# Expert selection, ranks and list products per token tile, in a hybrid state-space, attention and mixture-of-experts block

### Which function is being tuned?

```python
x = x + merged @ w_out
t = rms_norm(x, g_ffn)
g_logits = t @ w_group_router + b_group_router
g_sel = argmax(g_logits);  g_w = softmax(g_logits)[g_sel]
e_sel_logits = (einsum('td,gde->tge', t, w_expert_router) + b_expert_router)[g_sel]
top_v, top_i = top_k(e_sel_logits, 2);  top_w = softmax(top_v) * g_w
for grp in range(4):
    hid = silu(einsum('td,edf->tef', t, w_gate[grp])) * einsum('td,edf->tef', t, w_up[grp])
    y = y + einsum('tef,efd->td', hid * combine[:, grp, :, None], w_down[grp])
```

### What does the change do?

Selection is done in four parts, one for each token tile, between the parts of the output projection. The last half of the projection (tile 3, half 1) is cut into three pieces with routing, turns and ranks between them, so that `LATE` has a new order. `first_best` takes three operations, not five; the gathered group is got by adding -3e38 to the others; one-hot rows of 32 are made at once from the index. The reciprocal square root takes two operations for each of its three steps, not three. Each tile's rank is a product of its own, and the list product is added up tile by tile in one bank. ScalarE takes the squares of tile 3 in two halves and the exponentials tile by tile. The router's weights are loaded with the rows dealt as `(k p)`, with a second copy `g2b` of the gain in that order, and the turns read neighbouring columns.

```diff
-LATE = (("o", 0), ("o", 1), ("turn", 0), ("o", 2), ("route", 0), ("turn", 1), ("o", 3), ("route", 1),
-        ("turn", 2), ("o2", 3), ("route", 2), ("turn", 3), ("route", 3))
+LATE = (("o", 0), ("o", 1), ("turn", 0), ("o", 2), ("route", 0), ("turn", 1), ("o", 3, 0), ("rank", 0), ("turn", 2),
+        ("route", 1), ("last", 0, 2), ("turn", 3, 0), ("last", 2, 4), ("rank", 1), ("route", 2), ("last", 4, 8),
+        ("rank", 2), ("list", 0), ("list", 1), ("turn", 3, 1), ("list", 2), ("route", 3), ("rank", 3), ("list", 3))
...
             act.wait_ge(mg_done, KD)
-            for tt in range(TT):
-                read_out(act, ("o", tt, 1))
-                act.activation(junk, xr[:, tt, :], ACT.Square, accum_out=small[:, 24 + tt:25 + tt]).then_inc(ssq2_done, 1)
+            def squares(tt, half):
+                read_out(act, ("o", tt, half or 0))
+                cols = slice(0, D) if half is None else slice(half * 512, (half + 1) * 512)
+                if half is None:
+                    read_out(act, ("o", tt, 1))
+                at = tt if half in (None, 0) else TT
+                act.activation(oe[:, 0 if half is None else 1, cols], xr[:, tt, cols], ACT.Square,
+                               accum_out=small[:, 24 + at:25 + at]).then_inc(ssq2_done, 1)
+            def turned(tt):
                 b, n = of[("hT", tt, 1)]
                 act.wait_ge(full[b], n + 1)
                 act.activation(hT[:, 4:8, tt * P:(tt + 1) * P], pb[b][:, :].rearrange("p (k t) -> p k t", t=P),
                                ACT.Copy).then_inc(free[b], 1)
+            def normed(tt):
                 act.wait_ge(rstd2_done, tt + 1)
                 if tt >= 2:
                     act.wait_ge(row_out[tt % 2], 16)
...
                 act.wait_ge(xs2_done, tt + 1)
                 act.dma_start(hrow[tt * P:(tt + 1) * P, :], xs[:, tt % 2, :]).then_inc(row_out[tt % 2], 16)
-            act.wait_ge(dexp_in, 1)
-            act.activation(gtm, gtm, ACT.Exp)
-            act.activation(st4[6], st4[6], ACT.Exp).then_inc(dexp_out, 1)
+            def exps_of(tt):
+                act.wait_ge(dexp_in, tt + 1)
+                act.activation(gtm[:, tt, :], gtm[:, tt, :], ACT.Exp, accum_out=col[16 + tt])
+                act.activation(col[8 + tt], col[8 + tt], ACT.Exp).then_inc(dexp_out, 1)
+            squares(0, None)
+            turned(0)
+            normed(0)
+            squares(1, None)
+            turned(1)
+            exps_of(0)
+            normed(1)
+            squares(2, None)
+            squares(3, 0)
+            turned(2)
+            exps_of(1)
+            normed(2)
+            exps_of(2)
+            squares(3, 1)
+            turned(3)
+            normed(3)
+            exps_of(3)
...
             def rms(tt):
+                v, y, t = small[:, 40 + tt:41 + tt], small[:, 32 + tt:33 + tt], small[:, 44 + tt:45 + tt]
                 dve.wait_ge(ssq2_done, tt + 1)
-                v = small[:, 40 + tt:41 + tt]
                 link(dve.tensor_scalar(v, small[:, 24 + tt:25 + tt], 1.0 / D, EPS, ALU.mult, ALU.add))
-                rsqrt(small[:, 32 + tt:33 + tt], v, small[:, 44 + tt:45 + tt], rstd2_done)
+                if tt == TT - 1:
+                    dve.wait_ge(ssq2_done, TT + 1)
+                    link(dve.scalar_tensor_tensor(v, small[:, 24 + TT:25 + TT], 1.0 / D, v, ALU.mult, ALU.add))
+                mark(dve.tensor_scalar(y.bitcast(I32), v.bitcast(I32), -0.5, 1597463007.0, ALU.mult, ALU.add))
+                link(dve.tensor_scalar(v, v, -0.5, None, ALU.mult))
+                for n in range(3):
+                    link(dve.tensor_scalar(t, y, y, v, ALU.mult, ALU.mult))
+                    ins = dve.tensor_scalar(y, t, 1.5, y, ALU.add, ALU.mult)
+                    if n == 2:
+                        ins.then_inc(rstd2_done, 1)
+                    else:
+                        link(ins)
...
+            i4n, i32n = cst[:, C_N32:C_N32 + NGRP], cst[:, C_N32:C_Q]
+            def first_best(v, tmp, iota, best, at):
+                link(dve.tensor_reduce(best, v, AX.X, ALU.max))
+                link(dve.scalar_tensor_tensor(tmp, v, best, iota, ALU.is_equal, ALU.mult))
+                link(dve.tensor_reduce(at, tmp, AX.X, ALU.min))
+            def select(tt):
+                logits(tt)
+                read_out(dve, ("logit", tt))
+                gl, el = lg[:, tt, 0:NGRP], lg[:, tt, NGRP:NR]
+                g_best, g_at, first_value, first_at, second_at = (col[n] for n in range(5))
+                second = col[8 + tt]
+                first_best(gl, one4, i4n, g_best, g_at)
+                mark(dve.tensor_scalar(gtm[:, tt, :], gl, g_best, None, ALU.subtract))
+                link(dve.tensor_scalar(pen, i4n, g_at, -3e38, ALU.not_equal, ALU.mult))
+                link(dve.tensor_tensor(elm.rearrange("p (g e) -> p g e", e=EPG), el.rearrange("p (g e) -> p g e", e=EPG),
+                                       pen.unsqueeze(2).broadcast_to([P, NGRP, EPG]), ALU.add))
+                first_best(elm, first_of, i32n, first_value, first_at)
+                link(dve.tensor_scalar(ohe[:, tt, 0, :], i32n, first_at, None, ALU.is_equal))
+                link(dve.scalar_tensor_tensor(elm, ohe[:, tt, 0, :], -3e38, elm, ALU.mult, ALU.add))
+                first_best(elm, first_of, i32n, second, second_at)
+                mark(dve.tensor_scalar(ohe[:, tt, 1, :], i32n, second_at, None, ALU.is_equal))
+                order.wait()
+                dve.tensor_tensor(both[:, tt, :], ohe[:, tt, 0, :], ohe[:, tt, 1, :], ALU.add).then_inc(both_done, 1)
+                dve.tensor_tensor(second, second, first_value, ALU.subtract).then_inc(dexp_in, 1)
+                mark(dve.tensor_tensor(note[:, :, tt, 0:2, :], ohe[:, tt].unsqueeze(2).broadcast_to([P, 2, 2, NE]),
+                                       rec[:, tt, :, 0:2].unsqueeze(3).broadcast_to([P, 2, 2, NE]), ALU.mult))
+            def spot_of(tt):
+                src = filled(dve, ("rank", tt))
+                link(dve.tensor_tensor(ranked, ohe[:, tt], src[:, 0:NE].unsqueeze(1).broadcast_to([P, 2, NE]), ALU.mult))
+                dve.tensor_reduce(place[:, :, tt], ranked, AX.X, ALU.add).then_inc(free[4], 1)
+                read_out(dve, ("rank", tt))
+                mark(dve.tensor_tensor(spot[:, :, tt, :], tpos[:, 0:ROWS].unsqueeze(1).broadcast_to([P, 2, ROWS]),
+                                       place[:, :, tt].unsqueeze(2).broadcast_to([P, 2, ROWS]), ALU.is_equal))
+                dve.wait_ge(dexp_out, tt + 1)
+                second, total = col[8 + tt], col[16 + tt]
+                link(dve.tensor_scalar(col[24 + tt], second, 1.0, total, ALU.add, ALU.mult))
+                link(dve.reciprocal(rec[:, tt, 0, 2:3], col[24 + tt]))
+                link(dve.tensor_scalar(rec[:, tt, 1, 2:3], rec[:, tt, 0, 2:3], second, None, ALU.mult))
+                dve.tensor_tensor(note[:, :, tt, 2, :], ohe[:, tt],
+                                  rec[:, tt, :, 2:3].broadcast_to([P, 2, NE]), ALU.mult).then_inc(spot_done, 1)
             residual(0)
             residual(1)
+            mark(dve.tensor_copy(rec, cst[:, C_REC:C_N32].rearrange("p (t c f) -> p t c f", c=2, f=3)))
             rms(0)
             stream_out(0)
             residual(2)
             rms(1)
-            logits(0)
+            select(0)
             stream_out(1)
             residual(3, (0,))
             rms(2)
-            logits(1)
+            spot_of(0)
             stream_out(2)
+            select(1)
+            stream_out(3)
+            spot_of(1)
+            select(2)
             residual(3, (1,))
-            logits(2)
-            stream_out(3)
+            spot_of(2)
             rms(3)
-            logits(3)
-            read_out(dve, ("logit", TT - 1))
-            def over(a, n):
-                return a.unsqueeze(2).broadcast_to([P, TT, n])
-            def first_best(v, one, tmp, iota, n, best, at):
-                link(dve.tensor_reduce(best, v, AX.X, ALU.max))
-                link(dve.tensor_tensor(one, v, over(best, n), ALU.is_equal))
-                link(dve.scalar_tensor_tensor(tmp, one, -64.0, iota.unsqueeze(1).broadcast_to([P, TT, n]),
-                                              ALU.mult, ALU.add))
-                link(dve.tensor_reduce(at, tmp, AX.X, ALU.min))
-                link(dve.tensor_tensor(one, tmp, over(at, n), ALU.is_equal))
-            i4, i8 = cst[:, C_I4:C_I4 + NGRP], cst[:, C_I8:C_I8 + EPG]
-            gl, el = lg[:, :, 0:NGRP], lg[:, :, NGRP:NR].rearrange("p t (g e) -> p t g e", e=EPG)
-            first_best(gl, goh, gtm, i4, NGRP, st4[0], st4[1])
-            link(dve.tensor_tensor(gtm, gl, over(st4[0], NGRP), ALU.subtract))
-            link(dve.tensor_tensor(gsel, el, goh.unsqueeze(3).broadcast_to([P, TT, NGRP, EPG]), ALU.mult))
-            link(dve.tensor_reduce(esel, gsel.rearrange("p t g e -> p t e g"), AX.X, ALU.add))
-            first_best(esel, oh[0], etm, i8, EPG, st4[2], st4[3])
```

(186 more changed lines are left out.)

3 lines of the change are left out of this document (1 added, 2 removed).

### What does the profiler show before the change?

One profiled execution on the slowest core, in us unless ns is written; L12 is line 12 of the kernel. 1 busy time (PEld: TensorE's weight loads), 2 busy tenths in 40 slices (PEclk: granted clock), 3 DMA queues, 4 the chain that ended last, 5 costly groups with the idle time before them and its releaser, 6 DMA issues.

```text
span 661.2 us, 8103 instructions
## 1 busy us (share of the span) xinstructions
PE 592.0 (90%) x3283; PEld 332.9 (50%) x3283; DVE 221.0 (33%) x544; ACT 121.6 (18%) x289; POOL 71.8 (11%) x87
## 2 busy tenths in 40 slices
PE   3999798999999999999999965999999787888774
PEld 2887246545555554444444644655555444445341
DVE  3649798820022221232202353121221111111117
ACT  2320374001633324100001220011111000001100
POOL 9300000400000000000000001011111111110115
PEclk9999899999999999999999975999999999988987
DMA  9928005892101121121595176799999999999976
GB/s 236 242 82 315 13 21 172 89 178 70 52 24 53 63 64 63 64 74 52 201 423 234 44 288 258 285 414 418 420 419 418 419 419 420 420 419 421 399 251 247
DMA packets 47036, 151.52 MB, mean 229 GB/s; under 512 B 6043, under 2 KB 24011, under 8 KB 34704
## 3 DMA queue, kind: packets, MB, share of 16 engines
q1 hardware_dynamic: 39088, 136.32, 53.6%
q0 software_dynamic: 6272, 11.71, 7.8%
q10 hardware_dynamic: 1632, 2.88, 1.4%
HBM read 142.13 MB, written 16.74 MB: 240 GB/s over the span
## 4 chain that ended last, share of the span: by engine, by line
PE 63%; DMA 17%; DVE 13%; SPq 3%; issue 3%; ACT 1%; DVEq 0%; POOLq 0%; ACTq 0%
PE bank L1478 30%; PE bank L1793 11%; DMA slot<-in_w_expert_gate 9%; PE bank L1715 8%; DMA slot<-in_w_expert_up 5%; PE bank L1819 3%; DVE slot L1070 3%; DMA xr<-in_x 2%; DVE slot L1077 2%; PE bank L1773 1%; SPq L512 1%; PE bank L1646 1%; DVE xr L1441 1%; SPq L516 1%; PE bank L1486 1%
## 5 line engine op out<-in xcount | busy, mean ns | idle before, releaser
L1478 PE MATMUL bank<-hT,ring 128*128 128x512 f32 x256 | 113.1, 597 | 0.0
L1793 PE MATMUL bank<-slot,gates 128*64 128x256 f32 x480 | 81.2, 414 | 3.4 <-DMA slot<-in_w_expert_gate 2.0
L1478 PEld LDWEIGHTS bank<-hT,ring 128*128 128x128 f32 x256 | 47.6, 190 | 57.9 <-issue 57.8
L1793 PEld LDWEIGHTS bank<-slot,gates 128*64 128x64 f32 x480 | 48.1, 149 | 34.2 <-issue 15.3
L662 POOL DMA_INDIRECT xs<-normed_rows,early x16 | 16.2, 1015 | 397.3 <-DVE early L1378 278.6
L1715 PE MATMUL bank<-ring,gates 128*128 128x512 f32 x128 | 55.6, 592 | 0.0
L1413 DVE SCALAR_TENSOR_TENSOR gates<-bank,early,gates 128x256 f32<-128x256 f32 x16 | 7.7, 484 | 142.8 <-ACT gates L903 130.2
L1478 PE MATMUL bank<-ring,hT 128*128 128x256 f32 x192 | 43.9, 391 | 1.5 <-DMA ring<-in_w_in 1.5
L1478 PE MATMUL bank<-slot,ring 128*128 128x512 f32 x96 | 42.8, 593 | 0.0
L1478 PEld LDWEIGHTS bank<-ring,hT 128*128 128x128 f32 x192 | 37.6, 197 | 7.2 <-issue 1.8
L1793 PE MATMUL bank<-ring,gates 128*64 128x256 f32 x160 | 39.9, 407 | 0.0
(11 more groups left out here) (284 smaller groups left out, 704.2 us busy)
## 6 DMA issues: line engine op xcount, KB each, us to landing
slot<-in_w_expert_gate SPq DMA_DIRECT2D x17, 1024.0 KB, 23.1
slot<-in_w_expert_up SPq DMA_DIRECT2D x17, 1024.0 KB, 25.5
slot<-in_w_expert_down SPq DMA_DIRECT2D x17, 1024.0 KB, 29.2
ring<-in_w_in SPq DMA_DIRECT2D x13, 1024.0 KB, 10.4
ring<-in_w_expert_down SPq DMA_DIRECT2D x10, 1024.0 KB, 29.2
free<-in_w_expert_gate SPq DMA_DIRECT2D x5, 1024.0 KB, 29.2
free<-in_w_expert_up SPq DMA_DIRECT2D x5, 1024.0 KB, 29.2
ring<-in_w_expert_gate SPq DMA_DIRECT2D x5, 1024.0 KB, 26.1
```

The lines of the kernel that those rows point to most:

```text
L1478: ins = pe.matmul(dst, lhsT, rhs, start=(n == 0), stop=(n == len(pairs) - 1))
L1793: ins = pe.matmul(gu[u % 2][r, up * DE:(up + 1) * DE], xeT[:, u % 2, k, r], w[h][:, up, k, :], start=(k == 0), stop=(k == KD - 1))
```

### How long did it take before?

| quantity | value |
|---|---|
| time, median of 3 (lowest to highest) | 662.44 us (662.14 to 663.01) |
| the profiled execution's own time | 663.05 us |
| its span | 661.2 us |
| PE busy | 592.0 us (90%) |
| DVE busy | 221.0 us (33%) |
| ACT busy | 121.6 us (18%) |
| POOL busy | 71.8 us (11%) |
| DMA, mean rate over the span | 229 GB/s |
| chain that ended last | PE 63%, DMA 17%, DVE 13% |

### What did the forecast say?

It took the experts' weights to bound the kernel from the first expert tile on, the end moving with that tile's start. The store replacing the list as releaser, 1.5 us later, gave 662.4 + 1.5 = 663.9 us, range 661.0 to 666.4.

### Faster or slower?

Run time went up by 1.7%.

The changed kernel takes 673.42 us, median of 4 (672.71 to 675.59), against 662.29 us before: a ratio of 1.0166, 95% interval 1.0146 to 1.0187. It is 11 us slower. The profiled execution took 673.88 us, with a span of 672.0 us (661.2 before). Up to the output projection the two traces agree within about a microsecond.

A forecast was written before the change was run, and what follows sets the result against it.

The forecast's parts named there:

- What holds tile 0 back, and that the end follows it: First expert tile: waits for the gather, with DMA mostly idle until then; the end moves one for one, up to about 7 us.
- the last store of normed rows becomes the gather's releaser: Before the first gather: store issued at about 395.4, landing 8.7 us later at 404.1, 1.5 us later than the list's 402.6.
- the last projection half ends "some 4.4 us" later: Output projection, tile 3: routing work and a wait ahead of its last half shift the load at 384.1 by some 4.4 us.
- the work that moves ahead of the half: TensorE, before the last projection half: tile 2's router product (1.9 us), two rank products and a half turn come first.
- one wait of 1 to 2 us: TensorE, ahead of the last projection half: a wait of 1 to 2 us for tile 1's selection.
- the list is ready at 401.6 to 403 us: End of the fourth tile's serial selection chain: list ready at 401.6 to 403 us, against 402.6 before.
- the list path gaining up to 1 us: Selection to list: three tiles' selection moves under the projection, yet the list path gains 1 us at most.
- 16 operations from tile 3's logits to the one-hot rows: VectorE, fourth tile's selection: 16 operations of about 0.2 us each, 3.6 us together.
- those for its spots: VectorE, fourth tile, after its rank: eight operations for its spots, 1.6 us.

### Why was the prediction wrong?

The forecast was 663.9 us, in a range of 661.0 to 666.4; the kernel took 673.4. The direction was right, the size was not.

**What holds tile 0 back, and that the end follows it: right.** The forecast said that the experts' weights bound the kernel from the first expert tile on, and that the end moves with the first gather. Over eight kernels in which that gather landed between 407.4 and 417.5 us, the span less its landing stayed between 252.9 and 255.7 us. The forecast let this hold for up to about 7 us; it held for 10.1.

**That the last store of normed rows becomes the gather's releaser: right.** It took 8.7 us to land before and 9.3 after, beside weight loads both times. In the changed kernel GpSimd, which issues the gather, went on within 0.1 us of its landing, 1.6 us after the list.

**That the last projection half ends "some 4.4 us" later: this step failed.** It ended 10.3 us later, and the store followed by 10.7 us. Of this the forecast's sum had the work that moves ahead of the half (3.0 us) and one wait of 1 to 2 us (2.7 us in the trace, in two). The forecast left out three things:

- Half clock behind the wait. TensorE idled 2.1 us between short products, and its granted clock stood at 0.50 from 380 to 384 us: 3.4 us lost. This is the largest of the three. With unread products in that wait and nothing else changed, the clock stayed at 1.00, the last half ended 2.6 us and the first gathered rows came 2.8 us earlier, and the span fell from 672.0 to 667.9 us in its one run. With the ranks in banks of their own the wait went from tile 1's router product to its rank product, the clock fell there, and nothing was won (674.0 us); with that wait filled as well the last half ended 3.5 us earlier and the span was 3.6 us shorter.
- The bank. The forecast looked for TensorE's wait at tile 1's selection, and did not see that rank and router products share one PSUM bank, so that tile 1's router product waited 2.1 us for VectorE to read tile 0's ranks. That cost little by itself: without the sharing, VectorE's pace set a wait just as long, one step later.
- The start of the output projection, 1.1 us later, of which a wait of 0.78 us for bank 5 is in the trace. It was not tried alone.

On the clock, the Trainium skill's page "TensorE: Matmul & The Clock Gate", in "HAM oscillation — how this bites in real kernels", describes a kernel whose array waits for data in every step and starts each next step throttled, and advises to keep it busy by another order of the loop. The trace agrees, with one wait, for VectorE, and 3.6 us behind it for tile 1's router product, which takes 1.9 at full clock. With the last half back in one piece right behind that product the clock was 1.00 from 376 to 388 us.

**That the list is ready at 401.6 to 403 us, the list path gaining up to 1 us: wrong too,** it came at 408.6. In the changed kernel this follows from the step above: the list came 14.2 us after the end of the last half, and the forecast had 13.1 to 14.5. Its 16 operations from tile 3's logits to the one-hot rows took 3.8 us (forecast 3.6), those for its spots 1.6, as forecast. But VectorE's chain through all four tiles stands close behind. Even with the last half back in one piece (it ended at 385.6 us) the list came at 407.3, and with TensorE kept at full clock at 405.6, 3.0 us later than before. What is left goes with VectorE's chain: with the half in one piece and one of the four selections done twice, 3.5 us more of work, the list came 3.3 us later and the span was 3.0 us longer, so its chain had next to no slack. Before, one chain of operations from 391.1 to 396.5 us selected for all four tiles. Now each tile takes about 3.7 us, for a quarter of the columns. These are operations of the changed kernel's tile 3:

```profile
402.21 0.24 DVE L1349 TENSOR_SCALAR kT<-cst,kT 128x32 f32<-128x32 f32 x1
...
402.71 0.19 DVE L1332 TENSOR_REDUCE kT<-kT 128x1 f32<-128x32 f32 x1
```

Before, an operation on 32 columns took 0.19 us as well, but those were eight columns of each of four tiles. One on 128 columns took 0.29. VectorE's busy time on the profile's page rose from 221.0 to 233.0 us. Nor did the shorter square root save time: its step of two operations takes 0.55 us (0.27 and 0.21, with the gaps), that of three took 0.58 (0.16 each). The Trainium skill's page "VectorE: DVE Perf Modes", in "The TRN2 errata — SBUF-src ops pay a fixed extra latency per instruction", says that operations with sources in SBUF pay a fixed extra latency for each instruction, so that one large tile pays it once and many small ones each time. The trace agrees that most of the time is fixed, in 0.19 us for 32 columns and 0.29 us for 128. What part of it is due to the sources is not shown: an operation on 128 columns with one source in PSUM took 0.29 us too.

**A term that the forecast did not have: the gather itself.** It said that the gather starts later, not that it gets longer. In the changed kernel the loads of expert 5 are issued 1 us before the last store, and the last of them lands at 417.3 us, so that the gather runs beside them nearly to its end: 6.2 us, where it took 3.8, as that load landed at 406.0. With the half in one piece it took 3.7.

**The main cause, then:** the last projection half was put behind routing work that TensorE had to wait for, and it ended at 394.4 us, not at 384.1. The last store, the list and the loads of expert 5 all come behind it: the store landed at 410.2 us (398.9 before), the list was written at 408.6 (402.6), and the last of these loads landed at 417.3 (406.0). The first gather waited for the store and took 2.4 us longer, and its rows came 10.1 us later. Putting the half back in one piece right behind tile 1's router product took the time from 673.4 to 668.3 us, about half of the loss (that kernel has its ranks in other banks as well, which alone gave 674.0).

The other half is the list, which then holds the gather back: it came 4.7 us later than before. Keeping TensorE at full clock behind the last half brought it 1.7 us forward (666.5 us). The 3.0 us left go with VectorE's four small selections; that it is their number is argued from the durations above, and no kernel with one selection for all tiles and the rest of the change was run. How much of the store's 8 to 9 us is due to the loads beside it was not tried, nor was the saving of operations alone. About 1 us of the time is not placed.

### What carries over to other kernels?

Before independent work is put into the idle stretches of a chain, look for what the chain's last piece releases, here loads of weights, a store and through both a gather. A delay to that piece moves all of them, and the work put ahead of it can bring a wait of its own. A wait on TensorE is to be priced with the clock behind it: here 2.1 us of waiting brought 3.4 us of half clock. And on operations of 0.2 us that hardly depend on their width, splitting one pass over four tiles into four passes multiplies the time, even with fewer operations in each: 5.4 us became four times 3.7.

### What did the runs show of the hardware?

TensorE's clock fell after waits of 2.10 and 2.09 us that stood among short products, and after the first it was at 0.50 from 380 to 384 us, though TensorE was busy for all of these 4.00 us. In the kernel before it was at 0.50 from 388 to 390 us, behind a wait of 0.73 us that stood ahead of tile 3's router product, which took 3.3 us; in the changed kernel it was at 1.00 from 388 to 392 us, around a wait of 0.57 us ahead of tile 2's. Three weight loads of 1 MB, issued within 1 us of each other, landed 11.9, 14.0 and 16.5 us after their issue behind earlier loads, and a gather beside them took 6.2 us, where it took 3.8 with only 2.5 us of loads beside it. On VectorE a TENSOR_SCALAR on one column with two operations and two columns as its scalars took 0.27 to 0.28 us, where a TENSOR_TENSOR or a SCALAR_TENSOR_TENSOR on one column took 0.16. From the changed kernel:

```profile
376.72 0.28 DVE L1310 TENSOR_SCALAR small<-small 128x1 f32<-128x1 f32 x1
```
